# Hybrid encoder layer, float32 by split products: the last gate/up pair's combinations made in the second unit of the down projection

## The diff under test

`combine_glu` and both splits of the last pair are made in unit 45 in place of unit 44, and `spill_glu` of that pair is issued by SyncE one unit later, behind the loads of unit 46 and ahead of the load of pair 4. All other pairs stay where they were.

```diff
+PAIRS_AT = (*range(2, UG, 2), UG + 1)
...
-                if u < UG and u % 2 == 1:
+                if u < UG - 1 and u % 2 == 1:
                     spill_glu(u // 2)
+                if u == UG:
+                    spill_glu(UG // 2 - 1)
                 if u in (UG, UG + 1):
                     load_pair(4 + u - UG)
...
                 u, i = divmod(s - 1, 7)
-                if i == 1 and u % 2 == 0 and u <= UG:
+                if i == 1 and u in PAIRS_AT:
                     glu_hi_of(u // 2 - 1)
...
                 lo_of(s + 2)
-                if u % 2 == 0 and u <= UG:
+                if u in PAIRS_AT:
                     if i == 0:
                         combine_glu(u // 2 - 1)
                     elif i == 2:
```

## What the kernel has to compute

```python
x = x + jnp.concatenate([ya, yb, yc, yd], axis=-1) @ pr['w_out']
h2 = _rms(x, pr['ln2'])
x = x + (jax.nn.silu(h2 @ pr['w_gate']) * (h2 @ pr['w_up'])) @ pr['w_down']
```

## Where the time went without the edit

| | before |
|---|---|
| median of three runs | 2625.28 us |
| profiled execution, its own time | 2627.49 us |
| its span | 2625.8 us |
| PE busy | 2563.3 us (98%) |
| DVE busy | 1688.2 us (64%) |
| ACT busy | 1100.6 us (42%) |
| chain that ended last: PE | 54%, of which line 776 is 53% |
| DMA, whole span | 132 GB/s mean |

### Its profile

How to read it: one execution, slowest core, us unless ns; L and a number is a source line. 1 busy time by engine, 2 the same in 40 slices (tenths; PEclk the granted TensorE clock), 3 DMA queues, 4 the chain that set the end, 5 groups by cost and what they waited for, 6 DMA issues and landing times.

```text
span 2625.8 us, 45848 instructions
## 1 busy us (share of the span) xinstructions
PE 2563.3 (98%) x19411; PEld 2519.4 (96%) x19411; DVE 1688.2 (64%) x2297; ACT 1100.6 (42%) x1524; POOL 367.9 (14%) x192
## 2 busy tenths in 40 slices
PE   8999999999999999989999999999999999999998
PEld 7999999999988999989999999999999999999998
DVE  5846544411114743597777777787878766888887
ACT  5334555444444522443434343444444354333334
POOL 4443332322222343100000000000000000000000
PEclk8999999999999999999999999999999999999999
DMA  7323322222223373324544445454544474657453
GB/s 234 101 69 98 90 74 73 74 78 79 79 62 113 83 212 103 90 78 128 160 128 144 144 134 154 129 158 126 156 124 150 159 263 172 221 172 235 162 170 111
DMA packets 418501, 347.43 MB, mean 132 GB/s; under 512 B 15560, under 2 KB 395700, under 8 KB 417724
## 3 DMA queue, kind: packets, MB, share of 16 engines
q1 hardware_dynamic: 400500, 328.83, 41.7%
q10 hardware_dynamic: 17800, 15.69, 1.9%
HBM read 277.90 MB, written 66.60 MB: 131 GB/s over the span
## 4 chain that ended last, share of the span: by engine, by line
PE 54%; DVE 2%; DMA 1%; issue 1%; ACT 0%; SPq 0%; ACTq 0%; DVEq 0%
PE pair L776 53%; DMA f_raw<-in_w_down_dram 1%; DVE xq L1754 1%; DVE f_lo L1746 0%; PE pair L1190 0%; DVE gx_hi L1746 0%; DVE s_buf L1746 0%; DVE gx_lo L1746 0%; DVE gx_th L1746 0%; DVE glu_t L1746 0%; DVE acc L1746 0%; DVE gx_tl L1746 0%; ACT L1208 0%; DVE glu_lo L1746 0%; ACT f_hi L1208 0%
## 5 line engine op out<-in xcount | busy, mean ns | idle before, releaser
L776 PE MATMUL pair<-gx_lo,f_hi 128*128 128x288 f32 x2520 | 541.5, 296 | 6.2 <-DVE pre L1746 5.7
L776 PE MATMUL pair<-gx_hi,f_hi 128*128 128x288 f32 x2424 | 520.5, 296 | 4.5 <-issue 2.5
L1208 ACT ACTIVATE f_hi<-f_raw 128x1024 fp32r<-128x1024 f32 (+4 forms) x328 | 292.9, 894 | 526.0 <-PE pair L776 522.4
L776 PE MATMUL pair<-h_hi,w_hi 128*128 128x288 f32 x2208 | 492.3, 302 | 8.0 <-DVE h_lo L1754 4.0
L776 PE MATMUL pair<-h_hi,w_lo 128*128 128x288 f32 x2208 | 481.4, 297 | 0.0
L776 PE MATMUL pair<-h_lo,w_hi 128*128 128x288 f32 x2208 | 480.9, 297 | 0.0
L717 POOL TENSOR_TENSOR w_lo<-raw,w_hi 128x1024 fp32r<-128x1024 f32 x138 | 344.7, 2501 | 693.2 <-ACT w_hi L1208 692.6
L776 PEld LDWEIGHTS pair<-gx_lo,f_hi 128*128 128x128 f32 x2520 | 415.0, 188 | 6.8 <-DVE pre L1746 6.0
L776 PE MATMUL pair<-gx_lo,f_lo 128*128 128x288 f32 x1424 | 419.3, 294 | 0.0
L776 PEld LDWEIGHTS pair<-gx_hi,f_hi 128*128 128x128 f32 x2424 | 398.4, 188 | 5.2 <-issue 2.7
L776 PE MATMUL pair<-dx_hi,f_hi 128*128 128x288 f32 x1232 | 367.2, 298 | 9.2 <-DVE f_lo L1746 5.0
(11 more groups left out here) (226 smaller groups left out, 2860.3 us busy)
## 6 DMA issues: line engine op xcount, KB each, us to landing
raw<-in_w_in_dram SPq DMA_DIRECT2D x52, 1024.0 KB, 5.6
f_raw<-in_w_gate_dram SPq DMA_DIRECT2D x44, 1024.0 KB, 5.7
f_raw<-in_w_up_dram SPq DMA_DIRECT2D x44, 1024.0 KB, 9.3
glu_spill<-glu_hi SPq DMA_DIRECT2D x22, 1008.0 KB, 3.8
glu_spill<-glu_lo SPq DMA_DIRECT2D x22, 1008.0 KB, 3.8
dx_hi<-glu_spill SPq DMA_DIRECT2D x22, 1008.0 KB, 7.0
dx_lo<-glu_spill SPq DMA_DIRECT2D x22, 1008.0 KB, 9.7
f_raw<-in_w_down_dram SPq DMA_DIRECT2D x28, 640.0 KB, 6.5
```

Of the source, the lines that this page charges most:

```text
L776: return nc.tensor.matmul(out, lhsT, rhs, start=start, stop=stop, **kw)
L1208: return nc.scalar.activation(out, in_, f, **kw)
```

## Measured

The edit hardly moved the run time (+0.25%).

| | before | after |
|---|---|---|
| median | 2624.55 us (9 runs) | 2632.99 us (9 runs) |
| ratio, 95% interval | | 1.0025 (1.0016 to 1.0034) |
| profiled execution: its own time, span | 2627.49, 2625.8 us | 2630.22, 2628.5 us |
| PE busy | 2563.3 us | 2562.1 us |
| DVE busy | 1688.2 us | 1688.7 us |

The change costs a quarter of a per cent, 4 to 9 us by the interval. TensorE's and VectorE's busy times are the same within 1.2 us; the time is waiting.

The account below looks back on a forecast made before the run. TensorE bounds the kernel nearly everywhere; around unit 44, 4.2 us idle and about 2.5 us of clock make 6.7 us winnable, of which 1.5 to 2 us remain: 2623.8 us, between 2620.0 and 2628.0 in 8 cases of 10.

Parts of the forecast that it names:

- a gain of 1.5 to 2 us: Around units 44 to 46: what is left after unit 46 gives part of its earlier start back waiting for unit 47's weights.
- The stalls by VectorE's work shrink from 4.2 to about 3.5 us.: TensorE's idle time from the last pair's combination and low part: 4.2 us in unit 44 becomes about 3.5 in unit 45.
- The store goes out about 6 us later, and the load of pair 4 and the weights of unit 47 follow it.: SyncE's queue: store's second half near 2119 instead of 2112.95, load of pair 4 near 2123, weights of unit 47 near 2124.
- Unit 46 starts 2 to 4 us earlier: Start of unit 46: 2 to 4 us earlier, part of it given back waiting for the weights of unit 47.
- At 400 GB/s pair 4 and the weights land 8 us after the load of pair 4 is issued.: DMA queue before unit 47: load of pair 4 issued near 2123, weights near 2124 behind 2 MB, both landed near 2131.
- The clock, and the rival.: Unit 45's clock falls under full load and unit 47's weights come later: 2628 us; slower by over 0.2% had chance 0.04.

## Review

### Why the prediction was wrong

The prediction was 2623.8 us, within 2620.0 and 2628.0, from a gain of 1.5 to 2 us. The kernel got slower: 1.0025 of the time before (1.0016 to 1.0034).

The main cause is the order of SyncE's queue, not the work that was moved. The change issues the store of the last pair behind the weights of unit 46. The load of pair 4 waits for that store, and the weights of unit 47 stand behind that load. They arrive so late that TensorE idles for 5.21 us in unit 46, where before it did not wait: two of that unit's low parts stand behind the use of unit 47's weights in VectorE's program. With only this order of issues put in the kernel before, and all the work left in the first down unit, the ratio was 1.0021 (1.0011 to 1.0032), and TensorE idled for 5.45 us at the same place. With the work in the second unit and the weights of unit 47 issued ahead of the load of pair 4, the loss was gone (0.9997, 0.9988 to 1.0006); with both pairs loaded one unit later the kernel was faster than before (0.9988, 0.9979 to 0.9997).

Point by point:

- *The stalls by VectorE's work shrink from 4.2 to about 3.5 us.* Right in direction: 4.2 us of idle time around unit 44 became 0.5 us there and 2.7 us in unit 45.
- *The store goes out about 6 us later, and the load of pair 4 and the weights of unit 47 follow it.* Right. Counted from the start of unit 44, the second half of the store is 6.4 us later and the load of pair 4 3.3 us.
- *Unit 46 starts 2 to 4 us earlier.* Right: the fourth combination of unit 46's weights came 20.9 us after the start of unit 44 in place of 23.7, 2.8 us earlier.
- *At 400 GB/s pair 4 and the weights land 8 us after the load of pair 4 is issued.* This is the step that failed. They took 12.3 us. The rate of 400 GB/s was read from two stretches of 8 us in which the queue was full all the time, mostly with pairs in pieces of some 8 KB. Here it had run empty: while SyncE waited for the store, 0.09 MB moved in 1.5 us, and in the first 2.0 us after the load of pair 4 was issued only 0.18 MB. With the next pair's load moved away, so that only these 3.1 MB moved, they took 11.3 us, a mean of 276 GB/s. Of the 3.5 us above 400 GB/s, 1.6 lie in the first 2.0 us, 0.9 in the weights' pieces of 1 KB (310 GB/s), and 1.0 in the last 1.2 us, in which 0.07 MB moved before VectorE went on. In the changed kernel 0.9 MB of the pair behind moved as well, and it was 1 us more, in one execution of each. With the load of pair 4 issued 0.9 us later than I had it, counted from the start of unit 44, the weights came 5.2 us after the time that I had reckoned with, and that is more than the 1.5 to 2 us of gain that I had left.
- *The profile before had the right number.* There the load of pair 4 went out at 2120.57, and VectorE could take the weights at 2132.86: 12.3 us, as after. I had read the end of this as set by the weights' late issue (2125.70), and not asked how long the two transfers need if they go out together. With the store alone put behind the weights of unit 46 in the kernel before it was 11.9 us. So the load of pair 4 is the start of the count, and that load comes 3.3 us later in the change while TensorE needs the weights 2.8 us earlier. That the times are so nearly equal is in part chance: before, the first 0.4 MB were the end of unit 46's weights.
- *The clock, and the rival.* The strongest way to the other side was named rightly (the weights of unit 47 later than before, and a fall of the clock), but priced at 2628 us, 0.1% slower, when 0.25% was measured; slower by over 0.2% had been given 4 chances in 100. Twice eleven matmuls at half clock, 240 ns from one to the next in place of 132, took the place of 19. (These 19 cost 2.1 us before, where I had put 2.5 us from a granted share that counts idle time too.) The matmuls of the stretch were busy for 41.86 us in place of 41.25, so the clock is 0.6 of the 4.0 us and the waiting 3.4. The Trainium skill, in "TensorE: Matmul & The Clock Gate", Part 1 (the HAM clock gate), has 1.2 GHz for the idle and 2.4 GHz for the busy state of that clock; the trace agrees, with 240 ns at a granted clock of 0.50 and 132 ns at 1.00.

That weights issued first come first is seen when they went out ahead of both pairs: 5.7 us from issue to use with 4 MB behind. The Trainium skill says in "DMA: Bandwidth & Descriptors", Queues, rings and completion order, that each DMA engine takes a queue's descriptors in their order, but that completion has no such order. The runs agree with the first (5.7 us ahead of the pairs, 11.5 us behind one of them). Of the second they show only that 0.9 MB of the load behind had moved when the weights landed; in their traces no load of this stretch landed ahead of one issued before it.

What stays open: the profiled executions account for 4.0 us, just under the interval (4.2 to 8.9 us), where the medians are 8.4 us apart. The granted clock of the timed runs of the changed kernel was 0.986 to 0.993 with a mean of 0.989, and the profiled one was the highest of them; 35 runs of the kernel before had a mean of 0.991, and its profiled one 0.989. Longer dips of the clock in the others may be the rest. No trace of them was taken, so this is argued and not shown.

### What to carry to other kernels

When work moves, follow the transfers that it releases, and what stands behind them in the same queue, as far as the next one that an engine waits for. An engine that is idle for less can reach its next input before it is there: with the pairs loaded one unit later, moving this work brought the median from 2626.39 to 2621.34 us, and without that the queue took it back and more. A wait for a store's landing in the queue's own program lets the queue run empty, unless a transfer that is needed anyway stands behind the store. Weights that are needed next go ahead of 2 MB that are needed units later; and the time of a transfer is taken from the same pair of transfers in the profile, from the first issue to the first use, and not from a rate that other transfers reached.

### What the hardware showed that I had not expected

- 1.05 MB of weights in 1 KB pieces needed 5.7 us at most at the head of the queue, with 4 MB issued behind them, and 10.4 to 11.5 us when issued right behind a 2 MB load of 8 KB pieces. That load's second half landed 7.2 us after its issue in the kernel before and 8.5 us in the changed one.
- A shorter wait before a run of matmuls does not always bring a shorter dip of the clock: 3.64 us of idle time were followed by 24 matmuls at half clock, and 5.21 and 5.45 us by 11 and 12. So 1.6 us less of waiting gave nothing back in that execution.
